# Rolling the last two token tiles of an expert-gather stage into a loop, with its waits split off

## The chip, the cores and the metric

The kernel runs on one core of one Trainium2 chip. The metric is the device time of one execution in microseconds (us). A core has five engines that run their own instruction streams and meet at semaphores: TensorE (PE in the profile; its weight loads are shown as PEld), VectorE (DVE), ScalarE (ACT), GpSimd (POOL) and SyncE (SP). Sixteen DMA engines move data for all of them.

## The reference, cut to what matters

One layer works on 512 latent tokens of width 1024. First comes a token mixer (a gated convolution and a two-way RWKV-7 scan), then the expert mixer PEER, in which the change lies:

```python
def chunk_fn(hc):                                   # 128 tokens
    q = (hc @ wq).reshape(128, 8, 2, 128)
    s = jnp.einsum('chsd,hskd->chsk', q, subkeys)   # scores of 2 x 128 keys
    vals, idx = lax.top_k(s, 16)
    cand = vals[:, :, 0, :, None] + vals[:, :, 1, None, :]
    sc, pos = lax.top_k(cand.reshape(128, 8, 256), 16)
    ex = ...                                        # 16 expert numbers of 16384
    g = jax.nn.softmax(sc, axis=-1)
    act = jax.nn.gelu(jnp.einsum('chkd,cd->chk', u[ex], hc))
    return jnp.einsum('chk,chkd->cd', g * act, v[ex])
```

For each token, each of 8 heads picks 16 experts. A row of 1024 numbers (4 KB) of the table `peer_u` and one of `peer_v` is fetched for each. Then x = x + gt2 * rmsnorm(result).

## The kernel before, in words

Stages 1 to 5 (normalisation, projections, scan, output projection, queries and scores) take the first third of the time; stage 3 already holds a hardware loop, `with engine.Fori(1, PAIRS)`, on every engine. The change is in stage 6, the functions `pool6`, `scalar6`, `vector6` and `tensor6`, each built by `tiles6` (L1519), one instruction stream per engine.

Stage 6 has NT = 4 token tiles (t) of 128 tokens, 8 heads (h) each, and NSL = 16 slots (j) per head: 4 x 8 x 16 = 512 slots. The head's running number is g = 8t + h. For every slot:

- POOL issues two indirect DMAs (L1544), called gathers here: the 128 rows of `peer_u` that the tokens chose (to `u_ring`), and 128 rows of `peer_v` of the head before (to `v_ring`). A gather is 128 x 4 KB = 512 KB. Each ring has RING = 8 places, so a u gather waits until VectorE has used the row eight slots back (semaphore `dots`), a v gather until TensorE has (`experts_added`). At a head's start POOL also waits for `experts_chosen`.
- VectorE forms the dot product of the u rows with the tokens (L1861), 16 per head. Between the first nine dots of head g it puts the pieces of the top-k search of head g + 1 (`topk_beside`, L1692 to L1773), a chain of steps in which each waits for the one before (`linked`, semaphore `topk_links`). After slot 1 comes `softmax` (L1821, L1823). After the 16th dot it multiplies gelu and probability (L1878).
- ScalarE makes for each slot of head g - 1 a diagonal matrix of the weights (`diags`, L1590), at most four ahead of TensorE. After a head's 16 of them come `exps` of head g + 1 (L1596) and the gelu of head g (L1670). These two need different function tables, so each has a table load ahead of it.
- TensorE adds diagonal x v rows into two PSUM banks (`experts`, L1891): two products per slot, each of which stands in the trace as two matmul passes.

After a tile's last head, `finish` normalises and adds, and SyncE stores the tile. The order is written out by hand: each engine's stream holds all four tiles one behind the other, with `t` a Python number, so that each wait is for a constant.

In the last head the kernel before leaves out what would belong to a head after it: `if g + 1 < NT * HEADS` guards `exps` and `topk_beside`, and `elif t + 1 < NT` guards the copying of scores (`stage_scores`). A wait that is called ahead of an instruction is attached to that instruction; if there is one more wait than fits, it becomes an instruction of the sequencer (EVENT_SEMAPHORE). `apart(engine)` (L433) adds an increment of an otherwise unused semaphore, which takes up the waits before it in an EVENT_SEMAPHORE of its own.

Of the kernel before, what the change touches and what calls it, by code (L numbers as in the profile page):

```python
# [26 lines left out]
NT = T // P  # L27
# [44 lines left out]
def _layer(nc, stack, x, c, ctx_in, c_ctx, w_mod, b_mod, norm_gains, w_in, w_out, conv_w, tshift_mu,  # L72
# [360 lines left out]
    def apart(engine):  # L433

        engine.sem_inc(passed, 1)
# [1082 lines left out]

    def tiles6(engine, body, tail):  # L1519

        for t in range(NT):
            body(t, t == 0)
        tail()

    def late_head(t, h):
# [12 lines left out]
    def pool6(pool):  # L1538
        def gather(kind, g, hi, j, first):

            ring, table, sems, used = [(u_ring, peer_u[0], u_rows, dots), (v_ring, peer_v[0], v_rows, experts_added)][kind]
            if not (first and hi == 0 and j < RING):
                pool.wait_ge(used, NSL * g + j + 1 - RING)
            pool.indirect_dma_start(ring[:, j % RING, :], None, table,  # L1544
                                    bass.IndirectOffsetOnAxis(ap=idx[:, hi % 4, j:j + 1].bitcast(U32), axis=0)
                                    ).then_inc(sems[j % RING], 16)

        def body(t, first):
            for h in range(HEADS):
                g = t * HEADS + h  # L1550
                pool.wait_ge(experts_chosen, g + 1)
                if first and h == 0:
                    pool.wait_ge(queries_done, 4)
                for j in range(NSL):
                    gather(0, g, h, j, first)
                    if first and h == 0:
                        if j == 10:
                            pool.wait_ge(queries_done, HEADS)
                        if j >= 10:
                            gather(1, 0, 0, j - 10, True)  # L1560
                        if j == NSL - 1:
                            gather(1, 0, 0, 6, True)
                            gather(1, 0, 0, 7, True)
                    elif first and h == 1:
                        if j >= RING:
                            gather(1, 0, 0, j, True)
                    elif h:
                        gather(1, g - 1, h - 1, j, first)
                    else:
                        gather(1, g - 1, HEADS - 1, j, False)  # L1570

        def tail():
            for j in range(NSL):
                gather(1, NT * HEADS - 1, HEADS - 1, j, False)
        tiles6(pool, body, tail)

    def scalar6(act):
# [41 lines left out]
        def body(t, first):  # L1619
            for h in range(HEADS):  # L1620
                g = t * HEADS + h
                if h == 0 and not first:
                    act.wait_ge(dots, NSL * g)
                    nc.scalar.activation(h2cur, H2N[:, t, :], ACT.Identity).then_inc(h2_current, 1)
                late = late_head(t, h)
                act.wait_ge(experts_chosen, g + 1)
                if first and h < HEADS - 2:
                    act.wait_ge(scores_moved, h + 1)
                elif first:
                    act.wait_ge(late_scores_moved, 2 * (h + 2 - HEADS) + 2)  # L1630
                elif isinstance(t, int):
                    act.wait_ge(late_scores_moved, min(2 * h + 6, 2 * HEADS))
                if h < HEADS - 2:
                    stage_scores(t, h + 2)
                elif t + 1 < NT:
                    stage_scores(t + 1, h + 2 - HEADS)
                if first and h == 1:
                    square_rows(act, 1)
                    act.wait_ge(expert_weights, 1)
                    diags(0, 0, range(4))  # L1640
                    square_outputs(act, 2, 0)
                    diags(0, 0, range(4, 8))
                    square_rows(act, 2)
                    diags(0, 0, range(8, 12))
                    square_outputs(act, 3, 0)
                    diags(0, 0, range(12, NSL))
                elif first and h == 2:
                    square_rows(act, 3)
                    move_columns(act, 1)
                    move_columns(act, 2)  # L1650
                    act.wait_ge(expert_weights, 2)
                    diags(1, 1, range(NSL))
                    move_columns(act, 3)
                elif late is not None:
                    act.wait_ge(expert_weights, g)
                    diags(g - 1, (h - 1) % HEADS, range(6))
                    late_query(2 * late)
                    diags(g - 1, (h - 1) % HEADS, range(6, 13))
                    late_scores(2 * late)
                    late_query(2 * late + 1)  # L1660
                    diags(g - 1, (h - 1) % HEADS, range(13, NSL))
                    late_scores(2 * late + 1)
                elif h or not first:
                    act.wait_ge(expert_weights, g)
                    diags(g - 1, (h - 1) % HEADS, range(NSL))

                if g + 1 < NT * HEADS:
                    exps(g + 1)
                act.wait_ge(dots, NSL * (g + 1))
                nc.scalar.activation(gelu_dot[:, h % 2], acts[:, h % 2], ACT.Gelu).then_inc(gelus, 1)  # L1670
                if h == 0 and not first:
                    finish(t - 1)
# [8 lines left out]
    def vector6(dve):  # L1681
# [4 lines left out]
        def linked(g, n):  # L1686

            dve.wait_ge(topk_links, NL * g + n)

        def best_keys(g, hp):  # L1690

            dve.wait_ge(scores_staged, g + 1)  # L1692
            for s in range(2):
                i = nc.vector.max(v16[s][:, 0:8], SCs[:, hp % 2, s])
            i.then_inc(topk_links, 1)
# [37 lines left out]
        def best_pairs(g, first):  # L1733
            linked(g, 6)
            if not first:
                dve.wait_ge(probabilities_raised, g)
            nc.vector.max(top[:, 0:8], cand[:, 0:NCAND]).then_inc(topk_links, 1)

        def pairs_left(g):
# [78 lines left out]

        def softmax(g, hp):
            dve.wait_ge(probabilities_raised, g + 1)  # L1820
            nc.vector.reciprocal(exp_sum[:, 1:2], exp_sum[:, 0:1]).then_inc(probabilities, 1)  # L1821
            dve.wait_ge(probabilities, 2 * g + 1)
            nc.vector.tensor_scalar(softmax_w[:, hp % 2], prob, exp_sum[:, 1:2], None, ALU.mult).then_inc(probabilities, 1)  # L1823
# [23 lines left out]
        def body(t, first):  # L1847
            for h in range(HEADS):
                g = t * HEADS + h
                if h == 0:  # L1850
                    dve.wait_ge(h2_current, t + 1)

                if h >= 3 or not first:
                    dve.wait_ge(experts_added, NSL * (g - 2))
                for j in range(NSL):
                    if g + 1 < NT * HEADS:
                        topk_beside(g + 1, (h + 1) % HEADS, j)
                    if j == 2:
                        softmax(g, h)
                    dve.wait_ge(u_rows[j % RING], 32 * g + 16 * (j // RING) + 16)  # L1860
                    nc.vector.tensor_tensor_reduce(u_ring[:, j % RING, :], u_ring[:, j % RING, :], h2cur, 1.0, 0.0, ALU.mult, ALU.add,  # L1861
                                                   acts[:, h % 2, j:j + 1]).then_inc(dots, 1)
                    if first and (h, j) == (0, NSL - 1):
                        norm_outputs(dve, 1)
                    elif first and (h, j) == (1, 1):
                        norm_rows(dve, 1)
                    elif first and (h, j) == (1, 5):
                        norm_outputs(dve, 2)
                    elif first and (h, j) == (1, 11):
                        norm_rows(dve, 2)  # L1870
                    elif first and (h, j) == (1, NSL - 1):
                        norm_outputs(dve, 3)
                    elif first and (h, j) == (2, 5):
                        norm_rows(dve, 3)
                dve.wait_ge(gelus, g + 1)
                if h >= 2 or not first:
                    dve.wait_ge(weight_diagonals, NSL * (g - 1))
                nc.vector.tensor_tensor(expert_w[:, h % 2], gelu_dot[:, h % 2], softmax_w[:, h % 2], ALU.mult).then_inc(expert_weights, 1)  # L1878
                if h == 0 and not first:
                    finish(t - 1)  # L1880
# [709 lines left out]
```

## Time and profile before

| what | value |
|---|---|
| median of 3 runs | 2278.13 us |
| lowest, highest | 2269.21, 2279.8 us |
| the profiled execution's own time | 2269.21 us |
| its span, first to last instruction | 2267.4 us |
| instructions | 21659 |
| stage 6: first and last gather start at | 745.7 and 2244.8 us |

All rows below come from that one profiled execution, which is also the fastest of the three runs. Busy time is the time in which an engine executes something. Register and semaphore instructions belong to the sequencer and don't count as busy. "Idle before" is an engine's gap ahead of an instruction, with the one that seems to have ended it: "issue" means nothing that the profile shows, "remote" a semaphore update whose sender it can't name.

### The profile page before, as it was taken

How to read it: one execution, taken by the hardware profiler on the slowest of the kernel's cores; microseconds unless marked ns; L12 is line 12 of the kernel's file. 1: busy time of each engine (PE TensorE's matmuls, PEld its weight loads, DVE VectorE, ACT ScalarE, POOL GpSimd, SP SyncE). 2: the span in 40 equal slices, each digit the busy share in tenths (PEclk: the TensorE clock that was granted, in tenths of full speed). 3: DMA queues.
4: the chain of work that ended last, by engine and by line, in shares of the span. 5: the costliest groups of instructions: out<-in, count | busy, mean ns of one | idle time of the engine just before them, and what ended most of it. 6: DMA issues, size and time to landing. Idle time of an engine off the chain costs nothing.

```text
span 2267.4 us, 21659 instructions
## 1 busy us (share of the span) xinstructions
PE 1867.4 (82%) x6402; PEld 1008.5 (44%) x6402; DVE 1363.3 (60%) x3513; ACT 643.0 (28%) x1518; POOL 1186.9 (52%) x1543
## 2 busy tenths in 40 slices
PE   7999899999986897999889967867776776767777
PEld 2554357999985643444434422322222222322333
DVE  1189944777875584565465666566665646665551
ACT  3154412444533242222222221112211122112121
POOL 1100004455462465666666666666666666666663
PEclk9999999999998997999989988889989888989888
DMA  6344355445456699999999999999999999999996
GB/s 233 124 151 159 109 153 140 115 117 144 121 168 193 222 363 343 362 379 389 378 392 343 360 368 370 366 367 375 365 363 368 371 367 384 367 371 361 373 361 243
DMA packets 295117, 657.34 MB, mean 290 GB/s; under 512 B 71552, under 2 KB 141280, under 8 KB 295008
## 3 DMA queue, kind: packets, MB, share of 16 engines
q0 software_dynamic: 150336, 552.67, 64.1%
q1 hardware_dynamic: 144672, 103.36, 15.6%
q8 instruction: 51, 0.84, 0.2%
q14 instruction: 58, 0.48, 0.1%
HBM read 633.40 MB, written 22.54 MB: 289 GB/s over the span
## 4 chain that ended last, share of the span: by engine, by line
PE 31%; issue 14%; POOL 7%; DVE 6%; DMA 6%; another core or an unknown queue 4%; ACT 2%; ACTq 0%; DVEq 0%
PE banks L1891 23%; POOL arena L1544 7%; DMA arena<-in_peer_v_dram,arena 4%; DVE arena L1861 3%; PE banks L1912 3%; PE banks L553 2%; DMA arena<-in_peer_u_dram,arena 2%; PE banks L1464 1%; ACT arena L1590 0%; ACT L1596 0%; ACT L1670 0%; PE banks L1920 0%; DVE arena L1833 0%; PE banks L1143 0%
## 5 line engine op out<-in xcount | busy, mean ns | idle before, releaser
L1891 PE MATMUL banks<-arena 128*128 128x512 f32 x2048 | 1029.3, 656 | 316.0 <-issue 251.5
L1891 PEld LDWEIGHTS banks<-arena 128*128 128x128 f32 x2048 | 413.0, 208 | 919.0 <-issue 852.5
L1861 DVE CUSTOM_DVE_ANT_0 arena<-arena,banks 128x1024 f32<-128x1024 f32 x512 | 612.5, 1215 | 169.6 <-DMA arena<-in_peer_u_dram,arena 143.3
L1544 POOL DMA_INDIRECT arena<-in_peer_v_dram,arena x512 | 481.8, 941 | 366.0 <-issue 134.1
L1544 POOL DMA_INDIRECT arena<-in_peer_u_dram,arena x512 | 481.4, 940 | 194.6 <-issue 145.4
L1590 ACT ACTIVATE arena<-arena 128x128 f32<-128x128 f32 x512 | 191.0, 398 | 881.6 <-remote 315.6
L1878 DVE TENSOR_TENSOR arena<-arena 128x16 f32<-128x16 f32 x32 | 5.7, 178 | 214.8 <-issue 120.9
L2462 PE MATMUL banks<-arena 128*128 128x512 f32 x224 | 109.1, 593 | 0.7 <-ACT arena L2132 0.7
L2547 PE MATMUL banks<-arena 128*128 128x512 f32 x192 | 85.7, 605 | 5.8 <-issue 5.8
L760 POOL TENSOR_TENSOR arena<-arena 128x512 f32<-128x512 f32 x48 | 52.3, 1124 | 64.5 <-issue 49.5
L1912 PE MATMUL banks<-arena 128*128 128x384 f32 x256 | 85.4, 485 | 0.0
L2079 POOL DMA_DIRECT2D bk_scratch<-arena x8 | 4.3, 533 | 113.1 <-DVE arena L2328 113.1
L1912 PEld LDWEIGHTS banks<-arena 128*128 128x128 f32 x256 | 47.8, 189 | 34.0 <-issue 3.9
L925 DVE SCALAR_TENSOR_TENSOR arena<-banks,arena 64x64 f32<-64x64 f32 x176 | 49.8, 283 | 17.3 <-PE banks L1041 14.3
L2547 PEld LDWEIGHTS banks<-arena 128*128 128x128 f32 x192 | 36.8, 194 | 51.8 <-issue 51.8
L2075 POOL DMA_DIRECT2D vs_scratch<-arena x4 | 2.3, 585 | 109.5 <-ACT arena L2191 109.5
L727 POOL TENSOR_TENSOR arena<-arena 64x256 f32<-64x256 f32 x12 | 7.7, 640 | 99.3 <-DMA arena<-tri_scratch 99.3
L553 PE MATMUL banks<-arena 128*128 128x512 f32 x128 | 57.0, 593 | 0.0
L2462 PEld LDWEIGHTS banks<-arena 128*128 128x128 f32 x224 | 42.0, 189 | 24.6 <-issue 19.2
L733 POOL TENSOR_TENSOR arena<-arena 64x14 f32<-64x14 f32 (+6 forms) x168 | 44.6, 266 | 13.2
L731 POOL TENSOR_TENSOR arena<-arena 64x14 f32<-64x14 f32 (+6 forms) x168 | 44.1, 262 | 13.2
L898 DVE TENSOR_TENSOR arena<-banks,arena 128x128 f32<-128x128 f32 x96 | 25.8, 287 | 40.9 <-PE banks L1027 40.8
(322 smaller groups left out, 2480.4 us busy)
## 6 DMA issues: line engine op xcount, KB each, us to landing
arena<-in_w_mod_dram SPq DMA_DIRECT2D x18, 1024.0 KB, 6.8
arena<-in_peer_wq_dram SPq DMA_DIRECT2D x16, 1024.0 KB, 10.8
arena<-in_w_in_dram SPq DMA_DIRECT2D x27, 512.0 KB, 4.1
arena<-kr_scratch SPq DMA_DIRECT2D x96, 128.0 KB, 3.6
arena<-in_peer_u_dram,arena POOLq DMA_INDIRECT x512
arena<-in_peer_v_dram,arena POOLq DMA_INDIRECT x512
arena<-in_w_mod_dram SPq DMA_DIRECT2D x3, 2048.0 KB, 12.6
bk_scratch<-arena POOLq DMA_DIRECT2D x8, 768.0 KB, 3.8
```

What stands on the lines that cost most here:

```text
L553: m = nc.tensor.matmul(psum[bank + h][:, :], a, wo[:, k, 512 * h:512 * h + 512], start=k == 0, stop=k == KT - 1)
L731: step(nc.gpsimd.tensor_tensor(t, tri[:, 0:j, j:j + 1].broadcast_to([8 * 2 * NB, j, w]), inv[:, j:j + 1, j + 1:SUB].broadcast_to([8 * 2 * ...
L733: step(nc.gpsimd.tensor_tensor(inv[:, 0:j, j + 1:SUB], inv[:, 0:j, j + 1:SUB], t, ALU.add))
L760: nc.gpsimd.tensor_tensor(dst[:, d].rearrange("p i (a b) -> p i a b", b=SUB), src, own, ALU.mult).then_inc(base_spread, 1)
L925: last = nc.vector.scalar_tensor_tensor(dst[rows, cols], C2[d][rows, cols], pc_all[rows, 2 * cp + d, c:c + 1], TMPS[rows, d, cols], ALU.mu ...
L1544: pool.indirect_dma_start(ring[:, j % RING, :], None, table, bass.IndirectOffsetOnAxis(ap=idx[:, hi % 4, j:j + 1].bitcast(U32), axis=0)).t ...
L1590: nc.scalar.activation(diag[:, j % 4], ident, ACT.Identity, scale=expert_w[:, hp % 2, j:j + 1]).then_inc(weight_diagonals, 1)
L1861: nc.vector.tensor_tensor_reduce(u_ring[:, j % RING, :], u_ring[:, j % RING, :], h2cur, 1.0, 0.0, ALU.mult, ALU.add, acts[:, h % 2, j:j + ...
L1891: m = nc.tensor.matmul(PO[h][:, :], diag[:, j % 4], v_ring[:, j % RING, 512 * h:512 * h + 512], start=hp == 0 and j == 0, stop=hp == HEADS ...
L1912: m = nc.tensor.matmul(LATE_QUERY_BANKS[i % 2][:, 0:3 * P], wq2[i // 2 % 2][:, k, a:a + P], h2T[:, k], start=k == 0, stop=k == KT - 1)
L2462: m = nc.tensor.matmul(psum[bx][:, 0:T], wring[:, j, k, :], hT[:, k, TC:TT], start=k == 0, stop=k == KT - 1)
L2547: m = nc.tensor.matmul(psum[CONV_BANKS[q][j]][:, 0:T], wring[:, j, k, :], hT[:, k, TC:TT], start=k == 0, stop=k == KT - 1)
```

## The change

Tiles 0 and 1 stay written out, with `t` a Python number. Tiles 2 and 3 become two passes through one loop body (`Fori(2, NT)`), in which `t` is a register. Every wait in the loop that depends on `t` is then against a register, and the register is computed ahead of it. The three guards for the last head go, since the body has to be the same for both passes: the last head then copies scores (of a place that holds no scores), runs a top-k search on them and raises exponentials, none of which is used. And `apart` is put behind the waits of each gather, of each step of the top-k chain and of the softmax, in all four tiles, so that these waits no longer stand on the instruction itself.

```diff
     def tiles6(engine, body, tail):
 
-        for t in range(NT):
-            body(t, t == 0)
+        body(0, True)
+        body(1, False)
+        with engine.Fori(2, NT) as t:
+            body(t, False)
         tail()
...
             if not (first and hi == 0 and j < RING):
                 pool.wait_ge(used, NSL * g + j + 1 - RING)
+            apart(pool)
             pool.indirect_dma_start(ring[:, j % RING, :], None, table,
...
                 if h < HEADS - 2:
                     stage_scores(t, h + 2)
-                elif t + 1 < NT:
+                else:
                     stage_scores(t + 1, h + 2 - HEADS)
...
-                if g + 1 < NT * HEADS:
-                    exps(g + 1)
+                exps(g + 1)
                 act.wait_ge(dots, NSL * (g + 1))
...
         def linked(g, n):
 
             dve.wait_ge(topk_links, NL * g + n)
+            apart(dve)
 
         def best_keys(g, hp):
 
             dve.wait_ge(scores_staged, g + 1)
+            apart(dve)
...
             if not first:
                 dve.wait_ge(probabilities_raised, g)
+                apart(dve)
...
         def softmax(g, hp):
             dve.wait_ge(probabilities_raised, g + 1)
+            apart(dve)
...
                 for j in range(NSL):
-                    if g + 1 < NT * HEADS:
-                        topk_beside(g + 1, (h + 1) % HEADS, j)
+                    topk_beside(g + 1, (h + 1) % HEADS, j)
```

GpSimd's stream around a head's start in the third tile, before (sequencer instructions that only wait are not listed; names in brackets are the semaphores waited for):

```order
L1544 DMA arena<-in_peer_u_dram,arena 128x1024 [waits dots]
L1544 DMA arena<-in_peer_v_dram,arena 128x1024 [waits experts_added]
L1544 DMA arena<-in_peer_u_dram,arena 128x1024 [waits dots]
L1544 DMA arena<-in_peer_v_dram,arena 128x1024 [waits experts_added]
L1544 DMA arena<-in_peer_u_dram,arena 128x1024 [waits dots]
```

The same engine in the changed kernel, from the end of a head on and into the next, within the loop (lines are three higher there):

```order
L1547 DMA arena<-in_peer_v_dram,arena 128x1024 [waits experts_added]
L1545 REGISTER_ALU
L1547 DMA arena<-in_peer_u_dram,arena 128x1024 [waits dots]
L1547 DMA arena<-in_peer_v_dram,arena 128x1024 [waits experts_added]
L1554 REGISTER_ALU
L1545 ISA [waits experts_chosen]
L1547 DMA arena<-in_peer_u_dram,arena 128x1024 [waits dots]
```

About one register operation per two gathers is new (134 in a body of 256 gathers), and each wait is a sequencer instruction of its own ahead of its gather.

ScalarE at the end of the last head, before: behind the 16 diagonals of head 30 stands the gelu of head 31, and then the diagonals of head 31:

```order
L1590 ACTIVATE arena<-arena 128x128 [waits experts_added] x15
L1670 ACTIVATE arena<-arena 128x16 [waits dots]
L1590 ACTIVATE arena<-arena 128x128 [waits experts_added,expert_weights]
L1590 ACTIVATE arena<-arena 128x128 [waits experts_added] x15
```

And in the changed kernel, the end of the loop body and what is behind it:

```order
L1593 ACTIVATE arena<-arena 128x128 [waits experts_added]
L1597 REGISTER_ALU
L1598 REGISTER_ALU [waits experts_chosen]
L1599 ACT_TABLE_LOAD
L1599 ACTIVATE arena<-arena 128x16 [waits probabilities]
L1671 REGISTER_ALU
L1672 ACT_TABLE_LOAD
L1672 ACTIVATE arena<-arena 128x16 [waits dots]
L1523 REGISTER_ALU
L1523 COMPARE_AND_BRANCH
L1593 ACTIVATE arena<-arena 128x128 [waits experts_added,expert_weights]
```

Two table loads and the exponentials (L1599) come between the last diagonal of head 30 and the gelu of head 31 (L1672), and the loop's branch behind it.

VectorE between two dots of a top-k step, before:

```order
L1861 ISA arena 128x1
L1764 TENSOR_TENSOR arena<-arena,banks 128x800 [waits topk_links]
L1769 TENSOR_REDUCE banks<-arena 128x16 [waits topk_links]
L1773 CAST arena<-banks 128x16 [waits topk_links]
L1861 ISA arena<-arena,banks 128x1024 [waits u_rows0]
```

and in the loop of the changed kernel, where each of these steps has a register operation and a wait instruction ahead of it:

```order
L1866 ISA arena 128x1
L1690 REGISTER_ALU
L1769 TENSOR_TENSOR arena<-arena,banks 128x800 [waits topk_links]
L1690 REGISTER_ALU
L1774 TENSOR_REDUCE banks<-arena 128x16 [waits topk_links]
L1690 REGISTER_ALU
L1778 CAST arena<-banks 128x16 [waits topk_links]
L1865 REGISTER_ALU
L1866 ISA arena<-arena,banks 128x1024 [waits u_rows0]
```

## Rows read from the trace of the kernel before

**Rows 1.** The page: span, busy us and instructions by engine.

```profile
span 2267.4 us, 21659 instructions
PE 1867.4 (82%) x6402; PEld 1008.5 (44%) x6402; DVE 1363.3 (60%) x3513; ACT 643.0 (28%) x1518; POOL 1186.9 (52%) x1543
```

**Rows 2.** Tiles 1, 2, 3: length, busy (count) PE PEld DVE ACT POOL, clock, DMA.

```profile
1137.60:1509.20 371.60, 297.25 (x656) 129.09 (x654) 220.72 (x653) 83.85 (x195) 239.66 (x256) 0.90 0.97 367
1509.20:1877.40 368.20, 264.55 (x511) 102.89 (x511) 222.28 (x646) 80.49 (x186) 240.83 (x256) 0.87 0.97 366
1877.40:2245.00 367.60, 271.23 (x533) 106.66 (x532) 205.56 (x575) 77.11 (x180) 239.63 (x256) 0.88 0.98 369
```

**Rows 3.** Timeline of POOL from 1801 us: start, length, instruction, idle before.

```profile
1802.86 0.94 POOL L1544 DMA_INDIRECT arena<-in_peer_v_dram,arena  x1 [0.30 <-remote]
...
1809.11 0.94 POOL L1544 DMA_INDIRECT arena<-in_peer_v_dram,arena  x1 [4.06 <-remote]
```

**Rows 4.** Groups by line, POOL, 768 to 2267 us: busy, mean ns, idle before.

```profile
L1544 POOL DMA_INDIRECT arena<-in_peer_v_dram,arena x512 | 481.8, 941 | 366.0 <-issue 134.1 <-PE banks L1891 109.9 <-remote 107.7
L1544 POOL DMA_INDIRECT arena<-in_peer_u_dram,arena x501 | 470.9, 940 | 167.9 <-issue 142.7 <-DVE arena L1861 20.0 <-remote 5.2
```

**Rows 5.** Waits, 768 to 2267 us: in total, times, longest us.

```profile
DVE arena L1861 <- DMA arena<-in_peer_u_dram,arena: 136.5, 103, 7.4
POOL arena L1544 <- remote: 112.9, 47, 4.5
```

**Rows 6.** Line 1543, POOL's wait instructions: duration ns min/median/max, first and last start.

```profile
L1543 POOLq EVENT_SEMAPHORE  x31: 17/17/17, 774.4 to 2169.3; - x31
```

**Rows 7.** Line 2083, the loop of stage 3 on POOL, same columns.

```profile
L2083 POOLq ALU_OP  x3: 35/35/35, 202.7 to 298.8; - x3
L2083 POOLq COMPARE_BRANCH  x3: 40/45/58, 202.7 to 298.8; - x3
```

**Rows 8.** Line 1533, SyncE's loop in stage 6, same columns.

```profile
L1533 SPq FUSED_REGOPS  x4: 50/55/700, 1167.8 to 1923.1; - x4
L1533 SPq COMPARE_BRANCH  x4: 23/44/709, 1186.0 to 2264.9; - x4
```

**Rows 9.** Timeline of DVE, 1786 to 1797 us.

```profile
1787.32 1.22 DVE L1861 CUSTOM_DVE_ANT_0 arena<-arena,banks 128x1024 f32<-128x1024 f32 x1 [0.82 <-DMA arena<-in_peer_u_dram,arena]
...
1791.15 0.98 DVE L1764 TENSOR_TENSOR arena<-arena,banks 128x800 f32<-128x800 f32 x1
1792.16 0.99 DVE L1769 TENSOR_REDUCE banks<-arena 128x16 f32<-128x800 f32 x1
...
1795.65 1.22 DVE L1861 CUSTOM_DVE_ANT_0 arena<-arena,banks 128x1024 f32<-128x1024 f32 x1 [1.15 <-DMA arena<-in_peer_u_dram,arena]
```

**Rows 10.** Heads 30 and 31: length, DVE busy (count), clock, DMA share, GB/s.

```profile
2136.50:2182.00 45.50, 27.72 (x80) 0.89 0.97 373
2182.00:2225.40 43.40, 20.22 (x36) 0.87 0.97 371
```

**Rows 11.** Timeline of ACT, 1763 to 1768 us: a head's end.

```profile
1763.08 1.28 ACT L1596 ACT_TABLE_LOAD   x1
1764.37 0.31 ACT L1596 ACTIVATE arena<-arena 128x16 f32<-128x16 f32 x1
```

**Rows 12.** Timeline of all engines at the end, from 2222 us.

```profile
2222.86 35.46 PE L1891 MATMUL banks<-arena 128*128 128x512 f32 x76 [4.43 <-issue]
...
2224.72 0.34 PEld L1891 LDWEIGHTS banks<-arena 128*128 128x128 f32 x1 [0.52 <-issue]
...
2225.15 0.20 ACT L1670 ACTIVATE arena<-arena 128x16 f32<-128x16 f32 x1
...
2229.35 0.19 PEld L1891 LDWEIGHTS banks<-arena 128*128 128x128 f32 x1 [0.24 <-issue]
```

**Rows 13.** Chain that ended last, 2100 to 2267 us: start, us, what.

```profile
2112.61 6.55 DMA arena<-in_peer_v_dram,arena
```

**Rows 14.** Timeline of DVE at 1779 us: the second step of one softmax.

```profile
1778.85 0.23 DVE L1823 TENSOR_SCALAR arena<-arena 128x16 f32<-128x16 f32 x1 [5.05 <-remote]
```

## The prediction, made before the changed kernel ran

> **What bounds the kernel now.** I read the page first, then the busy time by stretch, then GpSimd's timeline. The page [rows 1] shows no engine that is always busy: TensorE 82% of a span of 2267.4 us, VectorE 60%, GpSimd 52%. The stretches of tiles 1, 2 and 3 [rows 2] show what does the work in stage 6: the DMA engines are 0.97 to 0.98 busy at 366 to 369 GB/s, in tiles of about equal length (371.6, 368.2, 367.6 us). A tile has 256 gathers, so one takes 368.2 / 256 = 1.44 us on average.
>
> GpSimd's timeline [rows 3] shows how that mean comes about. Gathers start every 0.94 + 0.30 = 1.24 us, and then there is a pause (4.06 us here). The pauses stand ahead of v gathers: those are idle 366.0 us in total, u gathers only 167.9 [rows 4], of which 0.30 x 512 = 154 and 0.30 x 501 = 150 us are the plain gap. So v gathers wait some 212 us for TensorE to free a place of the ring, u gathers 18 us. VectorE waits 136.5 us for u rows in the same stretch [rows 5]. GpSimd is thus 0.2 us per gather faster than what it feeds, and its pauses take up the difference. An instruction more in its stream lengthens the time only where it isn't in the shade of the gather that is running, and only to the extent that pauses don't shrink for it.
>
> **The change, part by part.** The sum is made against the profiled execution's own 2269.2 us.
>
> 1. Waits split off on GpSimd. 1024 gathers get a wait instruction, which lasts 17 ns [rows 6], and in tiles 2 and 3 the body's 134 register operations run twice, 268 x 35 ns [rows 7]. If all of it lay on the path: 1024 x 0.017 = 17.4 us plus 9.4 us = 26.8 us. The kernel has 31 such wait instructions already, one at each head's start, and the gap is 0.30 us in the timeline even where a release is named [rows 3]; the sequencer handles the next instruction while the 0.94 us of the running one pass. Below nothing: a gather without an attached wait might start a little sooner, but the pauses, which are set by TensorE and the DMA engines, would grow by the same amount; no gain. I take 0 for the steady flow.
>
> 2. The end of a pause. With the wait in an instruction of its own, the gather is dispatched only after the wait has ended. Its price lies between 0 and the whole gap of 0.30 us, at the waits that were long: 47 with 112.9 us in total, a mean of 2.4 us [rows 5]. That is 0 to 14 us, and a gain is excluded, since the wait itself stays. The data queued in the DMA engines covers part of it. I take 0.05 us each, +2 us.
>
> 3. Waits split off on VectorE. Per head 17 waits and about 16 register operations come in. At 17 to 50 ns each (GpSimd's rows are the nearest, VectorE's may be a little longer) that is 0.6 to 1.6 us per head. Two steps of the chain follow each other now with 0.03 us between them [rows 9]; I expect about 0.1 us, in six places of a head, 0.4 us. What hides it: VectorE is busy 27.72 us of a head's 45.50 [rows 10], and even within the nine slots that hold the search it waits 0.82 and 1.15 us for u rows ahead of a dot [rows 9]. Taken as 0. Without the cover it is 32 x 0.6 = 19 us, up to 50 us. No gain is possible, since nothing leaves VectorE's path.
>
> 4. Register operations on ScalarE and TensorE in the loop. About one per slot, 35 ns. ScalarE is busy 80.49 us of 368.2 and TensorE 264.55 [rows 2]; taken as 0. If each of 256 slots paid it, 9 us.
>
> 5. The loop's entry and its one backward branch, per engine. In stage 3 a branch takes 40 to 58 ns and the register work about as much [rows 7]: under 0.5 us for all engines. In stage 6, with the DMA engines full, SyncE's tiny loop once took 709 ns for the branch and 700 ns for the register operation after it [rows 8], 1.4 us. I take that, once for GpSimd (which is ahead and has pauses, so 0) and once for VectorE, ScalarE and TensorE, which stand at the same place of the work: +1.4, rounded to +2 us with the register set-up. The upper end is a rival, below.
>
> 6. The unused work of the last head. VectorE's search: head 30 holds it and head 31 doesn't, 27.72 - 20.22 = 7.5 us busy [rows 10]. Head 31 has 43.40 - 20.22 = 23.2 us idle, waiting for u rows, and the search ends after slot 8 of 16. Hidden: 0; 7.5 us if it weren't. ScalarE: one table load of 1.28 us, exponentials of 0.31 us [rows 11] and a table load for gelu, with the read-out some 3.1 us between the last diagonal of head 30 and the gelu that now starts at 2225.15 [rows 12]. Gelu would start at 2228.2, and with the product and the first diagonal (0.2 and 0.4 us, and their hand-overs) TensorE could have it at 2229.1. TensorE then is in an unbroken run of 76 passes from 2222.86, 35.46 us [rows 12]; 64 of them are head 31, so the first 12 are still head 30. A pass takes 0.34 + 0.52 = 0.86 us at 2224.72 and 0.19 + 0.24 = 0.43 us at 2229.35 [rows 12]. 76 passes at 0.43 would be 32.7 us and the run is 35.46, so some 6 are at 0.86: 6 x 0.86 + 6 x 0.43 = 7.7 us, until 2230.6. Hidden with 1.5 us to spare: 0. If the cover is gone, up to +3 us. The score copy (0.40 us) is nothing.
>
> The sum: 0 + 2 + 0 + 0 + 2 + 0 = +4 us, 2273.2 us against the profiled 2269.2. That execution was the fastest of three; on the median of 2278.1 the same change gives 2282 us.
>
> **Rivals.** *The branch goes to code that isn't there (slower).* The body on GpSimd has 256 gathers, 256 waits and 134 register operations. If an engine has to fetch the start of such a body again by a DMA, the fetch queues with the gathers. What a transfer takes in this stage is 6.55 us [rows 13]. GpSimd, VectorE with ScalarE, and TensorE would pay in turn: 3 x 6.55 = 20 us if nothing covers it, so 2298; it decides from about 4 us per engine on. For it: the loops of stage 3 are short, so their 45 ns say nothing of long bodies. Against it: GpSimd's share would fall into a pause, and it happens once.
>
> The Trainium skill ("Runtime: NRT & Kernel Launch", section "Instruction fetch mechanics") says that a taken branch to a target outside the two resident pages stalls until that page is fetched, and that most engines hold 512 instructions. GpSimd's body would be over that, so by that rule this rival's stall does occur; no row of this trace shows one for a long body.
>
> *The split waits lie on the path (slower).* If the sequencer does not run ahead of GpSimd, the pace becomes 1.24 + 0.017 + 0.035 and the pauses don't shrink, since they come from TensorE's lag: +26.8 us, 2305. VectorE's part would come on top of it up to the high end of step 3. It decides where the 0.30 us gap grows. Against it: the existing waits leave the gap as it is.
>
> *Fewer late releases (faster).* VectorE once waited 5.05 us for its own reciprocal, which had ended (L1821; the row of its second step [rows 14]), with the DMA engines full. A GpSimd that comes a little later after each wait would queue less and could meet fewer. If a fifth of the 112.9 us of pauses put down to "remote" went [rows 5], the gain is 22 us: 2256. Against it: the pace within a burst is not changed by steps 1 and 2.
>
> *The loop isn't the same work.* If the register waits were weaker, the count of gathers or dots would differ; the streams hold 2 x 256 gathers for tiles 2 and 3, so I give it nothing.
>
> **Chances.** The forecast, all extra instructions in the shade: 0.60, at 2282, its own range 2270 to 2290. The fetch: 0.14. The waits on the path: 0.13. Fewer late releases: 0.13. A difference under 0.5% (11 us) is about what a measurement of this kernel can't tell from none. So same 0.60, slower 0.27, faster 0.13. The range leaves out most of the faster case and the far end of the waits: 2266 to 2305.
>
> **What would show it.** Right: GpSimd's gap stays 0.30 us in all tiles, and tiles 2 and 3 take 366 to 372 us each; TensorE's last run is unbroken with gelu about 3 us later than the last diagonal. Wrong: a gap of 0.32 us or more on GpSimd; a hole of over 5 us in every engine where tile 3 begins; VectorE steps of the search over 0.2 us apart with no waits for u rows left; a tile 1 that is longer by the same share as tiles 2 and 3, which would put it on the split waits and not on the loop.

## The result, and the profile after

| what | before | changed |
|---|---|---|
| median of 4 runs | 2277.1 us | 2321.83 us |
| lowest, highest | 2269.21, 2279.8 us | 2307.8, 2323.51 us |
| the profiled execution's own time | 2269.21 us | 2311.85 us |

The ratio is 1.0165, with a 95% interval of 1.0137 to 1.0194: the changed kernel is slower by 1.65%. Measured twice more, it came out at 1.0132 [1.0106, 1.0157] and 1.0135 [1.0102, 1.0168]. 2282 us was forecast with a range up to 2305; the prediction was wrong, in size and in that it called the two kernels the same.

The changed kernel's page, beside [rows 1]: every engine has nearly the same busy time as before. 42 us of span came in and GpSimd's busy time grew by 4, VectorE's by 11. What was added is idle time.

```profile
span 2309.5 us, 24336 instructions
PE 1872.3 (81%) x6402; PEld 1010.1 (44%) x6402; DVE 1374.1 (59%) x3558; ACT 643.9 (28%) x1524; POOL 1190.7 (52%) x1543
```

Busy time by stretch, for tiles 0, 1, 2 and 3 of the changed kernel, from first gather to first gather (columns as in [rows 2]):

```profile
748.10:1148.90 400.80, 338.42 (x942) 169.62 (x943) 236.87 (x675) 103.01 (x230) 241.31 (x257) 0.92 0.93 349
1148.90:1532.50 383.60, 295.65 (x657) 125.45 (x656) 223.97 (x674) 84.79 (x198) 241.23 (x256) 0.90 0.94 357
1532.50:1907.10 374.60, 269.75 (x515) 105.53 (x514) 217.25 (x624) 77.75 (x182) 241.70 (x257) 0.86 0.95 358
1907.10:2287.50 380.40, 269.86 (x529) 107.64 (x529) 215.57 (x621) 79.97 (x187) 240.64 (x256) 0.86 0.94 356
```

and tile 0 of the kernel before, which the earlier rows did not hold:

```profile
745.70:1137.60 391.90, 338.32 (x941) 169.78 (x942) 234.88 (x675) 103.62 (x230) 242.24 (x257) 0.92 0.94 356
```

The tiles are longer by 8.9, 12.0, 6.4 and 12.8 us. Tiles 0 and 1 are written out in both kernels and lose as much as the two in the loop. The DMA engines fell from 0.97 to 0.94 in tile 1, from 367 to 357 GB/s: the same bytes over a longer tile. That was on the prediction's list of signs: a tile 1 that is longer by the same share puts it on the split waits, not on the loop.

GpSimd's groups and waits, changed kernel, 768 to 2310 us (as [rows 4] and [rows 5]). The v gathers' idle time went from 366.0 to 387.3 us and the u gathers' from 167.9 to 184.1: 37 us, nearly the whole loss. Since GpSimd's busy time hardly grew, this idle time has to grow with the span: the rows show where the time went by, not yet why.

```profile
L1547 POOL DMA_INDIRECT arena<-in_peer_v_dram,arena x512 | 483.1, 944 | 387.3 <-issue 131.6 <-remote 105.7 <-PE banks L1896 99.1
L1547 POOL DMA_INDIRECT arena<-in_peer_u_dram,arena x501 | 472.2, 942 | 184.1 <-issue 138.5 <-DVE arena L1866 20.4 <-PE banks L1896 19.6
...
POOL arena L1547 <- PE banks L1896: 118.7, 82, 11.3
POOL arena L1547 <- remote: 111.3, 37, 5.2
```

How a gather follows its release is best seen near the end, where TensorE sets the pace with a slot every 1.72 us: each slot releases both a diagonal on ScalarE and a v gather on GpSimd. The timeline of both engines, kernel before:

```profile
2234.28 0.40 ACT L1590 ACTIVATE arena<-arena 128x128 f32<-128x128 f32 x1 [1.32 <-PE banks L1891]
...
2234.51 0.93 POOL L1544 DMA_INDIRECT arena<-in_peer_v_dram,arena  x1 [0.79 <-PE banks L1891]
```

and in the changed kernel:

```profile
2271.20 0.40 ACT L1593 ACTIVATE arena<-arena 128x128 f32<-128x128 f32 x1 [1.32 <-PE banks L1896]
...
2271.97 0.94 POOL L1547 DMA_INDIRECT arena<-in_peer_v_dram,arena  x1 [0.78 <-PE banks L1896]
...
2272.92 0.40 ACT L1593 ACTIVATE arena<-arena 128x128 f32<-128x128 f32 x1 [1.32 <-PE banks L1896]
...
2273.69 0.94 POOL L1547 DMA_INDIRECT arena<-in_peer_v_dram,arena  x1 [0.78 <-PE banks L1896]
```

ScalarE's start serves as the clock for the release. The gather starts 0.23 us after it before (2234.51 - 2234.28) and 0.77 us after it now (2271.97 - 2271.20). The "idle before" in brackets doesn't show this, 0.79 and 0.78 us, since here it is the period of TensorE less the gather's own length. Only the distance to another engine that the same event releases shows the 0.54 us. It isn't one pair alone: over the v gathers of stage 6 that waited over 0.4 us and start within 1.3 us behind a diagonal that waited too, the median distance is 0.236 us before (66 pauses) and 0.772 us in the changed kernel (58 pauses).

### The profile page after: what moved, and what is told of

It reads as the page before. It is cut to its first block, busy times and chain, and to the rows that moved or that the text cites. A ratio compares the mean times of both kernels' runs of the same rounds, so it can differ in the third digit from the quotient of the medians.

```text
span 2309.5 us, 24336 instructions
## 1 busy us (share of the span) xinstructions
PE 1872.3 (81%) x6402; PEld 1010.1 (44%) x6402; DVE 1374.1 (59%) x3558; ACT 643.9 (28%) x1524; POOL 1190.7 (52%) x1543
## 4 chain that ended last, share of the span: by engine, by line
PE 45%; issue 19%; DVE 14%; another core or an unknown queue 12%; DMA 4%; ACT 3%; POOL 1%; SPq 0%; DVEq 0%; POOLq 0%; ACTq 0%
PE banks L1896 20%; PE banks L2552 4%; DVE arena L1866 3%; DMA arena<-in_peer_v_dram,arena 2%; PE banks L553 2%; PE banks L1917 2%; PE banks L2467 1%; POOL arena L1547 1%; PE banks L1464 1%; PE banks L2407 1%; PE banks L1057 1%; PE banks L1092 1%; PE banks L1096 1%; PE banks L1173 1%
## 5 line engine op out<-in xcount | busy, mean ns | idle before, releaser
L1547 POOL DMA_INDIRECT arena<-in_peer_v_dram,arena x512 | 483.1, 944 | 387.3 <-issue 131.6
L1722 DVE CAST banks<-arena 128x16 f32<-128x16 uint32 x33 | 5.9, 178 | 104.0 <-remote 71.1
L1731 DVE SCALAR_TENSOR_TENSOR banks<-arena,banks 128x8 f32<-128x8 uint32 (+5 forms) x231 | 35.2, 165 | 38.0 <-issue 37.7
L1728 DVE TENSOR_TENSOR arena<-arena,banks 128x8 f32<-128x8 f32 (+5 forms) x231 | 34.6, 157 | 30.3 <-issue 29.1
```

The lines of the kernel that those rows point to most:

```text
L1547: pool.indirect_dma_start(ring[:, j % RING, :], None, table, bass.IndirectOffsetOnAxis(ap=idx[:, hi % 4, j:j + 1].bitcast(U32), axis=0)).t ...
L1728: nc.vector.tensor_tensor(cand[:, at:at + m * w].rearrange("p (a b) -> p a b", b=w), v16a[:, r:r + m].unsqueeze(2).broadcast_to([P, m, w]) ...
L1731: i = nc.vector.scalar_tensor_tensor(cand_number[:, at:at + m * w].rearrange("p (a b) -> p a b", b=w), u16[:, 0, r:r + m].unsqueeze(2).bro ...
```

## The experiments

All ratios are against the kernel before, measured beside it on the same chip, with 95% intervals. 0.1% is 2.3 us. They fall into five questions. "Theory A" in the expectations is that the gather starts late after its release, B that VectorE's waits cost the time, C that the additional instructions or increments as such do, D that the loop does.

### 1. Which part of the change costs it?

**Only the gathers' waits split off**, everything written out, guards kept:

```diff
                 pool.wait_ge(used, NSL * g + j + 1 - RING)
+            apart(pool)
             pool.indirect_dma_start(ring[:, j % RING, :], None, table,
```

> The kernel before with only the gathers' waits split off on GpSimd, in all four tiles; no loop, VectorE and the last head as before. Theory A (late dispatch: a gather whose wait has to end first is dispatched 0.77 us after the release instead of 0.24 us, some 100 times): +25 to +40 us against before, gaps of an unwaited gather 1.24 to 1.25 us, and in the last run of TensorE each v gather starts 0.77 us after ScalarE's diagonal starts. Theory B (VectorE's split waits make the loss): within 5 us of before. Theory D (the loop and its branch make it): within 5 us of before.

Measured: 1.0071 [1.0046, 1.0096], and, run again later,

> split_gathers again, as the measure for the others of this call, on the same chip: +0.5 to +0.95%.

1.0104 [1.0075, 1.0133]. One line on one engine costs 0.7 to 1.0%, 16 to 24 us, where 0 + 2 was forecast; it is less than the 25 to 40 us that theory A expected. The timeline of ScalarE and GpSimd in the first of these shows the same 0.77 us as the changed kernel:

```profile
2248.89 0.40 ACT L1591 ACTIVATE arena<-arena 128x128 f32<-128x128 f32 x1 [1.32 <-PE banks L1892]
...
2249.66 0.94 POOL L1545 DMA_INDIRECT arena<-in_peer_v_dram,arena  x1 [0.79 <-PE banks L1892]
```

**Only VectorE's waits split off**, the four `apart(dve)` of the diff:

> The kernel before with only VectorE's waits split off (top-k chain and softmax), in all four tiles. Theory A: within 8 us of before, since VectorE's longer hand-overs (0.15 us instead of 0.035 us in about six places of a head) are hidden by its waits for u rows. Theory B: +20 to +40 us. Theory D: within 5 us.

Measured: 0.999 [0.9969, 1.0011]; a second time

> split_topk again, beside the others of this call on the same chip: -0.3 to +0.1% against before.

1.0017 [0.9992, 1.0043]. No cost that can be told from none.

**The whole change, but the waits split off only inside the loop** (`if not isinstance(g, int): apart(...)` at all five places):

> The changed kernel, but with the waits split off only inside the loop (tiles 2 and 3); tiles 0 and 1 have them as before. Theory A and B: about half of the loss, +15 to +25 us, with tiles 0 and 1 as long as before (some 392 and 372 us) and tiles 2 and 3 as in the changed kernel (375 to 381 us). Theory D (loop alone): the whole +43 us, or a hole of over 5 us where tile 3 begins.

Measured: 1.01 [1.0065, 1.0135]. In the profiled execution tiles 0 and 1, whose waits are attached, take 388.3 and 373.4 us, together no longer than the 391.9 and 371.6 before; tiles 2 and 3, with split waits, take 372.5 and 375.7 us instead of 368.2 and 367.6. The loss lies where the split and the loop are, and not in the tiles before. Half of what both splits cost (0.9 to 1.2%, below) and the loop (0.2%) would be some 0.7 to 0.8%, within the interval.

**Only the guards removed**, so that the last head does its unused work:

> The kernel before, unrolled and with attached waits, but the last head does the unused work: score copy, top-k search, exponentials with their two table loads. Working of the prediction: 0 to +3 us. If VectorE's extra 7.5 us or ScalarE's 3.1 us lie on the path at the end: +3 to +10 us, TensorE's last run broken before the diagonals of head 31.

Measured: 1.0007 [0.9988, 1.0027]: nothing that can be told from none.

### 2. Do the two splits make each other worse, and what does the loop add?

**The changed kernel again, and both splits without the loop**, guards kept, side by side:

> The changed kernel once more, as the measure for the runs beside it on the same chip. All theories: +1.4 to +1.9% (32 to 43 us).

> Both kinds of split waits in all four tiles, no loop, last head as before. So far split_gathers cost 0.71%, split_topk nothing, and loop_split_inside 1.00%. If the parts add up (the loop's register work costs some 12 us by itself, the rest of the loss would then be missing): +12 to +18 us. If the two splits hinder each other (VectorE's longer steps free u places later, and each late gather then lands on a VectorE that has less slack): +25 to +32 us, and the loop adds 10 to 15 us to it.

Measured: 1.0132 [1.0106, 1.0157] and 1.0108 [1.0076, 1.0141]. The 24 us of both splits lie between the two ranges expected. **The loop with one pass** keeps every form of the loop's code but has no way back (`body(2, False)` written out, then `Fori(3, NT)`):

> The changed kernel with tile 2 unrolled too, and the loop run once, for tile 3: the same splits everywhere, no backward branch taken, half the register operations. If register waits cost per head (0.09 us more from gelu to the product, gathers 0.58 us after the release in the median instead of 0.27): about 6 us less than the changed kernel. If the backward branch and its code fetch cost: 10 us or more less than the changed kernel. If neither counts: as the changed kernel.

Measured: 1.0103 [1.0071, 1.0134], 0.29 points under the changed kernel beside it, with overlapping intervals. Both splits once more, beside split_gathers_2 and split_topk_2:

> both_splits again. If the parts add up: as split_gathers_2 within 0.2%. If they hinder each other: 0.3% or more above the sum of split_gathers_2 and split_topk_2.

Measured: 1.009 [1.0066, 1.0114]. The gathers alone gave 1.0104 there and the top-k alone 1.0017, so the two together are no more than the sum: the splits aren't seen to make each other worse. And the pair a last time:

> The changed kernel again. Theory (the split waits on GpSimd cost some 0.9%, the loop with its code fetch 4 to 6 us more): 1.3% over the kernel before, 0.2 to 0.3 points above both_splits_3. Rival (the loop costs nothing beyond the splits): the same as both_splits_3 within 0.1 point.

> Waits split off on GpSimd and VectorE, everything written out, guards kept. Theory: 1.0% (0.9 to 1.1) over the kernel before, and 0.2 to 0.3 points under changed_3. Rival (the loop costs nothing): equal to changed_3 within 0.1 point.

Measured: 1.0135 [1.0102, 1.0168] and 1.0121 [1.0099, 1.0143]. Both times the changed kernel lies above both splits, by 0.24 and 0.14 points, and both times within the intervals. So the loop with the unused head is worth some 3 to 5 us, if anything; this isn't shown, only pointed at twice.

### 3. Which gathers?

The split for one kind of gather only (`if kind == 1: apart(pool)` for v, `kind == 0` for u):

> The kernel before with only the v gathers' waits (on TensorE) split off; u gathers as before. Theory A (late dispatch after a release): v gathers have most of the real waits (some 200 of 230 us), so nearly the whole loss of split_gathers: +0.5 to +0.7%. Theory C (extra instructions or increments as such): half of it, +0.35%.

> Only the u gathers' waits (on VectorE) split off. Theory A: 0 to +0.2%, since u gathers hardly wait. Theory C: +0.35%, as much as split_v_only.

Measured: v 1.0047 [1.0028, 1.0065], u 1.001 [0.9989, 1.0031]. The v gathers are those that really wait: of the 94 pauses over 0.4 us ahead of a gather in the timeline of the kernel before, 85 stand ahead of a v and 9 ahead of a u. Both kernels have the same number of additional instructions. Where an instruction doesn't wait, the split is nearly free; where it waits, it is paid.

### 4. The increment, the extra instruction, or the wait that stands alone?

`apart` does three things: it adds an instruction, it increments a semaphore, and it takes the wait off the gather. **The increment ahead of the wait** leaves the wait on the gather:

```diff
+            apart(pool)
             if not (first and hi == 0 and j < RING):
                 pool.wait_ge(used, NSL * g + j + 1 - RING)
             pool.indirect_dma_start(ring[:, j % RING, :], None, table,
```

> The kernel before with the same extra increment per gather on GpSimd, but ahead of the wait, so that the wait stays on the gather itself: as many instructions and semaphore increments as in split_gathers, nothing split off. Theory A: within 5 us of before, gather 0.24 us after the release. Theory C (the 1024 extra instructions or increments as such cost it): the same loss as split_gathers, +25 to +40 us.

Measured: 1.0034 [1.001, 1.0058], more than theory A expected and less than theory C. Split_gathers, measured beside it, lies 0.37 points higher. The increment ahead of the wait **twice**:

> Two extra increments ahead of each gather's wait, which stays on the gather. inc_ahead with one cost 0.34% (0.10 to 0.58), which theory A had at nothing. If an extra sequencer instruction or semaphore update as such costs it: twice that, +0.6 to +0.7%. If it was no effect of the increments: 0 to +0.3%, and no more than with one.

Measured: 1.0054 [1.0027, 1.0081]. In both the release is taken up as fast as before. In the kernel with one increment it is 2241.45 - 2241.21 = 0.24 us:

```profile
2241.21 0.40 ACT L1591 ACTIVATE arena<-arena 128x128 f32<-128x128 f32 x1 [1.32 <-issue]
...
2241.45 0.93 POOL L1545 DMA_INDIRECT arena<-in_peer_v_dram,arena  x1 [0.79 <-issue]
```

**The wait written twice** has no increment: the first wait becomes an instruction of its own, the second stays on the gather, where it is always already met.

```diff
                 pool.wait_ge(used, NSL * g + j + 1 - RING)
+                pool.wait_ge(used, NSL * g + j + 1 - RING)
```

> The kernel before with each ring wait of a gather written twice: the first becomes a wait instruction of its own on the sequencer, without an increment, the second stays on the gather. Theory A (late dispatch): as split_gathers_2, +0.6 to +0.8%. Theory C in the form 'the increments cost it': half of split_gathers_2 or less, +0.0 to +0.35%.

Measured: 1.0068 [1.0044, 1.0093]. Split_gathers_2, measured beside it, gave 1.0104, 0.36 points more, with overlapping intervals. The wait instructions of double_wait (duration ns, min/median/max) and its gather behind a release:

```profile
L1544 POOLq EVENT_SEMAPHORE  x1008: 17/17/43, 755.6 to 2257.0; - x168
```

```profile
2245.46 0.40 ACT L1591 ACTIVATE arena<-arena 128x128 f32<-128x128 f32 x1 [3.16 <-PE banks L1892]
...
2246.20 0.94 POOL L1545 DMA_INDIRECT arena<-in_peer_v_dram,arena  x1 [3.37 <-PE banks L1892]
```

The instruction lasts 17 ns and the gather starts 0.74 us after its release instead of 0.24. So the late start needs neither the increment nor more than those 17 ns; whether the increment adds to the cost in time isn't settled. What fits the distances: with the wait on the gather, the sequencer has about 0.5 us of that gather's handling behind it when the release comes; with a wait instruction in front, that handling begins only after the release. The trace shows the distances, not the handling itself.

What stays open: an additional instruction, with the wait left on the gather, costs 0.34%, and two cost 0.54%. The release is as fast as before there, and no row accounts for those 8 to 12 us. One candidate is untested: the packets of queue q14, which brings instructions, number 37 from 740 us on in the kernel before, 45 with one increment and 53 with two. Against it, split_topk and split_u_only have 41 and no cost that can be told from none.

The 0.7 to 1.0% of the split may hold such a share as well. Two pairs measured side by side have the same number of additional instructions, and differ in what waits apart: split_gathers and inc_ahead, split_v_only and split_u_only. Both differ by 0.37 points, 8 us, the first by 9 us plus or minus 5 between the means of its times. So of the 16 to 24 us some 8 can be put down to the late start itself; how the rest divides is open.

### 5. Would an earlier gelu shrink the pauses?

VectorE waits long at the product for gelu. A rival for the cause of GpSimd's pauses was that this lag of the weights sets the pace. In the 21 heads from head 3 of tile 1 on, ScalarE does 12 of the 16 diagonals, then exponentials and gelu, then the last four (`diags(..., range(12))`, and `range(12, NSL)` behind the gelu):

> The kernel before, but in the 21 heads from head 3 of tile 1 on ScalarE makes the next exponentials and the gelu after 12 of the 16 diagonals and the last 4 diagonals behind them. Theory that the pauses come from TensorE's lag at a head's start (VectorE waits 214 us in all for gelu, which stands behind the diagonals that TensorE paces): VectorE's wait ahead of the product falls to a third in these heads, the pauses ahead of v gathers shrink, -1 to -4%. Rival: the DMA engines set the pace, and nothing changes: within 0.3%; or the two table loads (2.6 us) now starve TensorE in mid-head: +0.5 to +2%.

Measured: 1.0026 [1.0006, 1.0046]. The product's waits on VectorE in this kernel (total, times, longest):

```profile
DVE arena L1881 <- ACT arena L1671: 82.0, 14, 23.0
...
DVE arena L1881 <- issue: 57.0, 18, 13.3
```

and in the kernel before:

```profile
DVE arena L1878 <- issue: 120.9, 18, 13.2
DVE arena L1878 <- ACT arena L1670: 93.9, 14, 15.6
```

They fell from 214.8 to 139.0 us, by a third, where a fall to a third was expected, and the v gathers' idle time only from 366.0 to 362.0 us. There is no gain in time: the kernel is 0.26% slower. So the 76 us that went were slack, and the rival isn't borne out, though the wait was only shortened.

## Why the prediction was wrong, point by point

**What bounds the kernel** was read rightly as far as it went: GpSimd's pauses end late and the DMA engines lose what the pauses gain. The share of 0.97 [rows 2] was taken as cover. It was no full one: it fell to 0.94 in the changed kernel, where the gathers come later.

**Step 1 (waits in the steady flow, 0)**: the pace held, the zero did not quite. The distance of gathers that don't wait is 1.242 us before and 1.246 us in the changed kernel (medians over the timeline). The 4 ns aren't the split's: split_gathers has 1.242 us, and split_topk, which leaves GpSimd's stream as it was, 1.246. The sequencer works in the shade of the running gather, as reasoned, and that is why step 2 is wrong. But an additional instruction per gather, with the releases as fast as before, cost 0.34%, 8 us, where this term was nothing, and the cause stays open. The bound of 26.8 us was not reached.

**Step 2 (the end of a pause, 47 x 0.05 = +2 us) is the step that failed.** The mechanism was named, "the gather is dispatched only after the wait has ended", and both factors of the term were too small. The price was bounded by the gap of 0.30 us between two gathers [rows 3]. That gap is what is left over when the handling runs beside the gather ahead; when nothing runs ahead, the whole handling shows, and the runs gave 0.24 us grown to 0.77, so 0.53 us. The count was 47 with 112.9 us, from the one row of waits named "remote" [rows 5], though the prediction's own sum had the v gathers wait some 212 us; the timeline has 94 pauses over 0.4 us, many of them put down to TensorE. 94 x 0.53 = 50 us would be the whole. The gathers' split alone cost 16 to 24 us, of which some 8 can be put down to the late start itself: a sixth to a half of the 50. That the ring's places and the work queued in the DMA engines cover the rest is an explanation; it is measured as a total and not traced pause by pause.

**Step 3 (VectorE's splits, 0)** held in its result. Linked steps now stand 0.15 us apart, where 0.1 was expected and 0.03 was there before [rows 9]. VectorE, changed kernel, the same three steps: 1826.15 + 0.98 = 1827.13, and the next starts at 1827.28.

```profile
1826.15 0.98 DVE L1769 TENSOR_TENSOR arena<-arena,banks 128x800 f32<-128x800 f32 x1
1827.28 0.99 DVE L1774 TENSOR_REDUCE banks<-arena 128x16 f32<-128x800 f32 x1
1828.42 0.17 DVE L1778 CAST arena<-banks 128x16 uint32<-128x16 f32 x1
```

The cover was the one named: VectorE's wait for u rows went from 136.5 us in 103 waits [rows 5] to

```profile
DVE arena L1866 <- DMA arena<-in_peer_u_dram,arena: 78.7, 58, 6.5
```

and the kernel with this split alone showed no loss. These waits scatter, from 107.0 us (inc_ahead) to 136.5 where VectorE's stream is untouched; with this split alone they are 86.3 and 105.2 us, in two later profiles of the changed kernel 70.9 and 96.1. So a part of the cover is used up, at most half.

**Step 4 (registers on ScalarE and TensorE, 0)**: not tried by itself. The one-pass loop at 1.03% beside both splits at 1.08% shows no cost. It has only one of the two passes, though, so it would pay 4.5 of the 9 us, and each ratio is uncertain by 0.3 points, 7 us: the zero isn't contradicted, and the 9 us aren't excluded.

**Step 5 (entry and back branch, +2)** was too small for the way back; the rival of the fetched code was right in kind. The loop's own instructions, changed kernel, line 1523 (duration ns min/median/max, first and last start). A branch's first start is the way back, a FUSED_REGOPS' last start is where the engine goes on in the second pass:

```profile
L1523 POOLq FUSED_REGOPS  x2: 50/52/55, 1503.4 to 1886.2; - x2
L1523 PEldq FUSED_REGOPS  x2: 73/73/73, 1513.4 to 1889.1; - x2
L1523 ACTq FUSED_REGOPS  x2: 50/50/50, 1513.8 to 1889.0; - x2
L1523 DVEq FUSED_REGOPS  x2: 51/51/51, 1514.1 to 1896.5; - x2
...
L1523 POOLq COMPARE_BRANCH  x2: 40/46/53, 1881.6 to 2255.5; - x2
L1523 ACTq COMPARE_BRANCH  x2: 40/42/45, 1888.7 to 2265.4; - x2
L1523 PEldq COMPARE_BRANCH  x2: 76/146/217, 1888.8 to 2265.3; - x2
L1523 DVEq COMPARE_BRANCH  x2: 60/62/63, 1890.8 to 2267.5; - x2
```

GpSimd branches at 1881.6 and goes on at 1886.2, VectorE at 1890.8 and 1896.5: 4.6 and 5.7 us. ScalarE and TensorE need 0.3 us each. In two further runs of the same kernel GpSimd lost 2.5 and 5.3 us, VectorE 4.5 and 4.7. In each of these six holes a packet of 8 KB of the instruction queue starts, and the engine goes on 1.5 to 1.9 us later: in this profile at 1884.6 us, ahead of GpSimd's 1886.2, and at 1894.6, ahead of VectorE's 1896.5. The packets don't name the engine they are for. The DMA view of 1885 to 1900 us holds the instruction queue beside the gathers, and VectorE's timeline the hole:

```profile
q0 software_dynamic: 1226, 4.49, 85.9%
q14 instruction: 4, 0.03, 0.5%
...
1896.89 0.30 DVE L1698 MAX8 arena<-arena 128x8 f32<-128x128 f32 x1 [6.05 <-issue]
```

The Trainium skill's rule ("Runtime: NRT & Kernel Launch", "Instruction fetch mechanics"), that a taken branch out of the resident pages stalls until the page is fetched, is borne out by the trace on those two engines; no such stall stands in the rows of the other two. So the 6.55 us per engine, the time of a 512 KB gather, was too much by 1 to 4 us; the three engines in turn were wrong, and "a hole of over 5 us in every engine" didn't appear: here only VectorE's is that long. Both holes lie in stretches where the engines have pauses anyway, and the whole loop came to 3 to 5 us over both splits, within the intervals.

**Step 6 (unused work, 0)** held, in the numbers too. ScalarE and TensorE at the changed kernel's end:

```profile
2262.71 1.28 ACT L1593 ACTIVATE arena<-arena 128x128 f32<-128x128 f32 x4 [7.41 <-remote]
...
2263.16 37.24 PE L1896 MATMUL banks<-arena 128*128 128x512 f32 x80 [5.83 <-ACT arena L1593]
...
2264.01 1.28 ACT L1599 ACT_TABLE_LOAD   x1
...
2265.30 0.31 ACT L1599 ACTIVATE arena<-arena 128x16 f32<-128x16 f32 x1
...
2265.72 1.28 ACT L1672 ACT_TABLE_LOAD   x1
...
2267.01 0.22 ACT L1672 ACTIVATE arena<-arena 128x16 f32<-128x16 f32 x1
```

Gelu starts 3.0 us after the last diagonal (2267.01 - 2263.99), 3.1 was forecast, and TensorE's last run, 80 passes long, isn't broken by it.

**The rivals.** "Waits on the path" was priced by the pace, 17 + 35 ns on each of 1024 gathers, and decided "where the 0.30 us gap grows". The gap of 0.30 us didn't grow, and still the waits were on the path: the price that could be located sits at the ends of pauses. It had the sign right and the place wrong. "Fewer late releases": pauses put down to remote went from 112.9 us in 47 to 111.3 in 37, a little longer each, no gain.

**The account.** The changed kernel is 1.32 to 1.65% slower, 30 to 38 us. Both splits written out are 0.90 to 1.21%, 20 to 27 us of it: the gathers' 16 to 24 alone, VectorE's within its interval of nothing. The loop and the unused head are 3 to 5 us, within the intervals. At the middle values that is 24 + 4 = 28 us, near the 30 and 31 us of the two later measurements of the changed kernel. The first, 1.65%, lies 7 us above them with overlapping intervals, and nothing here owns those 7 us.

## What to carry to other kernels

The gap between two back-to-back instructions isn't the latency of one: it is what overlap has left. A change that forbids an engine to prepare an instruction ahead of its release is priced at the ends of waits: the count of real waits times the full handling time is the upper estimate (50 us here, of which 8 to 24 came), and the handling time is read from another engine that the same event releases. DMA engines busy at 0.97 were no full cover for the later gathers here: it is these gathers that feed them.

## What the runs showed of the hardware

- An indirect gather whose wait stands on it starts 0.24 us after its release; with the same wait in a 17 ns instruction of its own, 0.74 to 0.77 us. In the steady flow gathers follow each other every 1.242 to 1.246 us with either.
- On VectorE a wait of its own between two dependent steps makes 0.03 us into 0.15 us; the kernel with that alone was not measurably slower.
- A loop's way back to a body of hundreds of instructions, with the DMA engines at 0.94 to 0.95, stopped GpSimd for 2.5 to 5.3 us and VectorE for 4.5 to 5.7 us, and ScalarE and TensorE for 0.3 us.
- An additional instruction per gather on GpSimd, with the waits left where they were, cost 0.34% and two cost 0.54%, without any change at the releases; why is open.
